# HGRN2 and retention heads of a hybrid decoder step: query sigmoid, exponent differences, chunk states, sample-state additions and rotation waits placed anew

### What is the reference?

```python
f_gate = lb + (1.0 - lb) * jax.nn.sigmoid(hf)
log_f = jnp.log(jnp.maximum(f_gate, F_EPS))
k_hg = (1.0 - lb) * jax.nn.sigmoid(-hf)
# hgrn2_block, q = silu(hq)
b = jnp.cumsum(log_f, axis=1)
decay = jnp.where(causal, jnp.exp(b[:, :, None] - b[:, None, :]), 0.0)
scores = jnp.einsum('bthk,btshk,bshk->bhts', q, decay, k)
o = jnp.einsum('bhts,bshv->bthv', scores, v) + jnp.einsum('bthk,bhkv->bthv', q * jnp.exp(b), s0)
s_new = jnp.exp(b_last)[..., None] * s0 + jnp.einsum('bshk,bshv->bhkv', k * jnp.exp(b_last[:, None] - b), v)
# retention_block
q_r = rotary(heads(rq, RT_HEADS), pos)
k_r = rotary(heads(rk, RT_HEADS), pos) * (RT_DK ** -0.5)
```

### What was edited?

In the HGRN2 groups the exponent differences and the query clamp come ahead of the chunk states. The differences signal one by one. ScalarE takes the query sigmoid ahead of the exponentials. VectorE multiplies the query, adds the sample states, and then waits for the exponentials. Rotations wait only ahead of their last addition. In the retention groups the low sample rows come after the weight split and the key rotation, and the two sample jobs go from slots 12 and 13 to 14 and 15.

```diff
@@ -891,19 +891,23 @@
                 f(Fb[:, 0:T], Fb[:, 0:T], ACT.Copy, scale=OMLB[:, ds(n, 1)]).then_inc(k_ready, 1)
 
             def hg_exponentials(l, p):
-                act.wait_ge(diff_ready, l * HEADS + p + 1)
+                at = (l * HEADS + p) * (len(LEVELS) + 2) + 1
+                act.wait_ge(diff_ready, at)
                 f(T3[:, 0:T], T3[:, 0:T], ACT.Exp)
                 f(EN[:, :], B[:, TP:T], ACT.Exp, scale=-1.0)
                 for n in range(len(LEVELS)):
+                    act.wait_ge(diff_ready, at + n + 1)
                     for z, sign in zip(level_halves(n), (-1.0, 1.0)):
                         f(z, z, ACT.Exp, scale=sign)
+                act.wait_ge(diff_ready, at + len(LEVELS) + 1)
                 f(DQ[:, :], DK[:, :], ACT.Exp)
                 f(DK[:, :], DK[:, :], ACT.Exp, scale=-1.0).then_inc(exps_ready, 1)
 
-            def hg_query(l, p):
+            def hg_query_gate(l, p):
                 act.wait_ge(q_clamped, l * HEADS + p + 1)
                 sigmoid(T1, T, q_sig)
 
+            def hg_query(l, p):
                 act.wait_ge(decays_used, 1 + l * HEADS + p)
                 act.wait_ge(sn_decayed, 1 + l * HEADS + p)
                 f(E[:, 0:T], B[:, 0:T], ACT.Exp).then_inc(e_ready, 1)
@@ -1033,6 +1037,7 @@
                     b()
                 if kind == 0:
                     read_acc(Q, 1, tile + 1, None)
+                    hg_query_gate(l, head)
                     hg_exponentials(l, head)
                 split_hi(0, j + 1, (acc_full, 1 + tile + 2))
                 if kind == 0:
@@ -1235,23 +1240,28 @@
                 nc.vector.tensor_tensor_scan(B[:, 0:T], keep, T3[:, 0:T], 0.0, ALU.mult, ALU.add)
                 dve.drain()
 
+            def hg_query_clamp(l, p):
+                dve.wait_ge(acc_read[1], 1 + l * ACC_TILES + 2 * p + 1)
+                ts(T1[:, 0:T], Q[:, 0:T], CLAMP, None, ALU.max).then_inc(q_clamped, 1)
+
             def hg_exponents(l, p):
 
                 tt(T3[:, 0:TP].rearrange("p (c t) -> p c t", t=C), bcast(B[:, C - 1:TP:C], C),
                    B[:, 0:TP].rearrange("p (c t) -> p c t", t=C), ALU.subtract)
                 tt(T3[:, TP:T].rearrange("p (b t) -> p b t", t=DEC_SEQ), bcast(B[:, TP + DEC_SEQ - 1:T:DEC_SEQ], DEC_SEQ),
-                   B[:, TP:T].rearrange("p (b t) -> p b t", t=DEC_SEQ), ALU.subtract)
+                   B[:, TP:T].rearrange("p (b t) -> p b t", t=DEC_SEQ), ALU.subtract).then_inc(diff_ready, 1)
                 for n, h in enumerate(LEVELS):
                     tt(Z[:, n, :].rearrange("p (b t) -> p b t", t=2 * h), B[:, 0:TP].rearrange("p (b t) -> p b t", t=2 * h),
-                       bcast(B[:, h - 1:TP:2 * h], 2 * h), ALU.subtract)
+                       bcast(B[:, h - 1:TP:2 * h], 2 * h), ALU.subtract).then_inc(diff_ready, 1)
                 tt(DK[:, :].rearrange("p (b t) -> p b t", t=A), B[:, 0:TP].rearrange("p (b t) -> p b t", t=A),
                    bcast(B[:, AT:TP:A], A), ALU.subtract).then_inc(diff_ready, 1)
 
             def hg_query(l, p, j, mixed, steps):
                 n = l * HEADS + p
-
-                dve.wait_ge(acc_read[1], 1 + l * ACC_TILES + 2 * p + 1)
-                ts(T1[:, 0:T], Q[:, 0:T], CLAMP, None, ALU.max).then_inc(q_clamped, 1)
+                dve.wait_ge(q_sig, n + 1)
+                tt(Q[:, 0:T], Q[:, 0:T], T1[:, 0:T], ALU.mult)
+                for step in steps:
+                    step()
                 dve.wait_ge(k_ready, n + 1)
                 dve.wait_ge(exps_ready, n + 1)
                 tt(KE[:, 0:T], Fb[:, 0:T], T3[:, 0:T], ALU.mult)
@@ -1260,15 +1270,11 @@
                     left, _ = level_halves(m)
                     tt(left, left, level_halves(m, Fb[:, 0:TP])[0], ALU.mult)
                 tt(DK[:, :], DK[:, :], Fb[:, 0:TP], ALU.mult)
-                dve.wait_ge(q_sig, n + 1)
-                tt(Q[:, 0:T], Q[:, 0:T], T1[:, 0:T], ALU.mult)
                 dve.drain()
                 for m in range(len(LEVELS)):
                     _, right = level_halves(m)
                     tt(right, right, level_halves(m, Q[:, 0:TP])[1], ALU.mult)
                 tt(DQ[:, :], DQ[:, :], Q[:, 0:TP], ALU.mult)
-                for step in steps:
-                    step()
                 split_lo(0, j)
                 dve.wait_ge(e_ready, n + 1)
                 if mixed is not None:
@@ -1278,23 +1284,23 @@
                 dve.drain().then_inc(ew_ready, 1)
 
 
-            def rotate(c, dst):
+            def rotate(c, dst, before_write=None):
                 tt(halves(T1[0:64, 0:T]), ACC[64:P, c, :, 0:HALF], halves(sinT[64:P, :]), ALU.mult)
                 tt(halves(T1[64:P, 0:T]), ACC[0:64, c, :, 0:HALF], halves(sinT[0:64, :]), ALU.mult)
                 tt(halves(T2[:, 0:T]), ACC[:, c, :, 0:HALF], halves(cosT), ALU.mult).then_inc(acc_read[c], 1)
                 dve.drain()
+                if before_write is not None:
+                    dve.wait_ge(*before_write)
                 tt(dst[:, 0:T], T1[:, 0:T], T2[:, 0:T], ALU.add)
 
-            def rt_key(tile):
+            def rt_key(tile, keys_free=None):
                 dve.wait_ge(acc_full, 1 + tile + 1)
-                rotate(0, KE)
+                rotate(0, KE, keys_free)
 
             def rt_query(l, p, j, tile, mixed):
                 dve.wait_ge(acc_full, 1 + tile + 1)
                 split_lo(0, j)
-                if mixed is not None:
-                    dve.wait_ge(ot_full, mixed)
-                rotate(1, QD)
+                rotate(1, QD, None if mixed is None else (ot_full, mixed))
                 dve.drain()
                 tt(QS[:, TP:T], QD[:, TP:T], tab[:, ds(cols["q_dec"][0] + p * TS, TS)], ALU.mult)
                 nc.vector.tensor_copy(twice(KE), KE[:, TP:T].unsqueeze(1).to_broadcast([P, 2, TS]))
@@ -1420,7 +1426,6 @@
                     last.then_inc(scr_read[bank], 1)
                     bank = 1 - bank
                 dve.drain().then_inc(pts_ready, 1)
-                low_sample_rows(hh)
 
             def rt_b(l, p, scr):
                 hh = l * 2 * HEADS + HEADS + p
@@ -1463,18 +1468,19 @@
                 hgrn_rows = (lambda: low_sample_rows(hh - 1)) if steps else None
                 if kind == 0:
                     hg_gate(l, head, tile, hgrn_rows)
+                    hg_exponents(l, head)
+                    hg_query_clamp(l, head)
                     if b is not None:
                         b()
-                    hg_exponents(l, head)
                     if d is not None:
                         out_gate(hh - 1)
                     hg_query(l, head, j + 1, mixed, steps)
                 else:
+                    rt_key(tile, (tok_ready, hh) if after_hgrn else None)
                     if after_hgrn:
-
                         hgrn_rows()
-                        dve.wait_ge(tok_ready, hh)
-                    rt_key(tile)
+                    if c is not None:
+                        low_sample_rows(hh - 1)
                     if b is not None:
                         b()
                     for step in steps:
@@ -1548,6 +1554,7 @@
                     group(l, p + HEADS + 1, p + 1, 1, rt_stages(l, p), ot0 + 2 + HEADS + 2 * p)
                 a, *others = rt_stages(l, HEADS - 1)
                 a()
+                low_sample_rows((l + 1) * 2 * HEADS - 1)
                 out_gate((l + 1) * 2 * HEADS - 1)
                 for stage_ in others:
                     stage_()
@@ -1636,7 +1643,7 @@
 
 HG_JOBS = 5
 
-RT_SLOTS = ([4, 5, 6], [6, 7, 8, 9, 10], [12], [12, 13], [15, 16], [21, 22], [29])
+RT_SLOTS = ([4, 5, 6], [6, 7, 8, 9, 10], [12], [14, 15], [15, 16], [21, 22], [29])
 
 
 # ---- launch: one core; inputs and outputs as the reference has them ----
```

### Where does the old version spend its time?

One profiled execution on the slowest core, in us unless ns is written; L12 is line 12 of the kernel. 1 busy time (PEld: TensorE's weight loads), 2 busy tenths in 40 slices (PEclk: granted clock), 3 DMA queues, 4 the chain that ended last, 5 costly groups with the idle time before them and its releaser, 6 DMA issues.

```text
span 1725.2 us, 31447 instructions
## 1 busy us (share of the span) xinstructions
PE 1526.9 (89%) x12075; PEld 1231.1 (71%) x12075; DVE 932.1 (54%) x1437; ACT 661.2 (38%) x960; POOL 154.5 (9%) x126
## 2 busy tenths in 40 slices
PE   4688899999699999999967888999897999999994
PEld 3467777767578888788746666777675888887883
DVE  4766655555665555533366666455457555553334
ACT  3644523342353334421154454233326334332213
POOL 2111110000200000000031111000002000000002
PEclk8789989999899999999978999999998999999997
DMA  6122242221123322233321222223031322223321
GB/s 194 42 58 68 74 124 63 87 75 60 53 74 97 97 95 77 74 90 93 89 67 51 75 73 77 80 83 99 27 99 49 98 92 79 97 82 84 89 67 52
DMA packets 175035, 138.05 MB, mean 80 GB/s; under 512 B 5064, under 2 KB 169192, under 8 KB 174776
## 3 DMA queue, kind: packets, MB, share of 16 engines
q1 hardware_dynamic: 168192, 113.46, 22.3%
q0 software_dynamic: 5408, 18.60, 3.9%
q10 hardware_dynamic: 1372, 5.16, 0.9%
HBM read 125.12 MB, written 12.07 MB: 80 GB/s over the span
## 4 chain that ended last, share of the span: by engine, by line
PE 70%; DVE 11%; ACT 8%; DVEq 4%; issue 4%; ACTq 1%; DMA 1%; POOL 0%; SPq 0%
PE ACC L517 60%; DVEq L1285 2%; ACT WH L837 2%; DVE X L1207 1%; PE SCR L552 1%; PE SCR L669 1%; PE OT L639 1%; DVE Fb L1229 1%; PE OT L691 1%; PE SCR L616 1%; DVE WL L1167 1%; DVE Z L1245 1%; ACT Z L899 1%; DVE shared L1372 1%; DMA shared<-in_x_prompt_dram 1%
## 5 line engine op out<-in xcount | busy, mean ns | idle before, releaser
L517 PE MATMUL ACC<-XH,WH 128*128 128x280 f16 x2432 | 500.5, 288 | 69.9 <-DVE XL L1210 43.1
L517 PE MATMUL ACC<-XL,WH 128*128 128x280 f16 x2432 | 499.7, 288 | 0.0
L517 PE MATMUL ACC<-XH,WL 128*128 128x280 f16 x2432 | 498.8, 288 | 0.0
L1167 DVE SCALAR_TENSOR_TENSOR WL<-stage,WH 128x2048 f16<-128x2048 f32 (+1 forms) x116 | 255.5, 2203 | 158.4 <-ACT WH L837 146.7
L517 PEld LDWEIGHTS ACC<-XH,WH 128*128 128x128 f16 x2432 | 240.3, 101 | 137.1 <-DVE XL L1210 45.6
L517 PEld LDWEIGHTS ACC<-XL,WH 128*128 128x128 f16 x2432 | 242.2, 100 | 57.2
L517 PEld LDWEIGHTS ACC<-XH,WL 128*128 128x128 f16 x2432 | 242.2, 100 | 56.9
L837 ACT ACTIVATE WH<-stage 128x2048 f16<-128x2048 f32 (+1 forms) x116 | 204.8, 1765 | 101.8 <-PE ACC L517 86.0
L517 PE MATMUL ACC<-shared,WH 128*128 128x280 f16 x1408 | 225.2, 283 | 0.4 <-issue 0.3
L517 PEld LDWEIGHTS ACC<-shared,WH 128*128 128x128 f16 x1408 | 137.6, 98 | 31.0 <-issue 0.9
L517 PE MATMUL ACC<-shared,WL 128*128 128x280 f16 x704 | 141.4, 283 | 0.0
(11 more groups left out here) (245 smaller groups left out, 1767.9 us busy)
## 6 DMA issues: line engine op xcount, KB each, us to landing
stage<-in_w_in_dram SPq DMA_DIRECT2D x64, 512.0 KB, 5.3
stage<-in_w_a_dram SPq DMA_DIRECT2D x44, 512.0 KB, 4.4
stage<-in_w_b_dram SPq DMA_DIRECT2D x44, 512.0 KB, 4.5
stage<-in_w_down_dram SPq DMA_DIRECT2D x32, 384.0 KB, 3.2
stage<-in_w_down_dram SPq DMA_DIRECT2D x32, 320.0 KB, 3.6
out_dram<-shared POOLq DMA_DIRECT2D x16, 512.0 KB, 3.8
stage<-in_w_o_dram SPq DMA_DIRECT2D x16, 512.0 KB, 4.0
shared<-in_state_hgrn_dram POOLq DMA_DIRECT2D x8, 512.0 KB, 5.7
```

The costliest lines, as they stand in the source:

```text
L517: last = mm(ACC[:, acc, h, 0:HALF], lhs, x[:, xk + k, h * HALF:(h + 1) * HALF], start=begin, stop=end)
L1167: stt(out=WL[:, s, 0:width], in0=stage[:, s, 0:width], scalar=W_SCALE, in1=WH[:, s, 0:width], op0=ALU.mult, op1=ALU.subtract).then_inc(w_l ...
```

### How long did it take before?

| what | before |
|---|---|
| device time, median of 3 (lowest to highest) | 1724.31 us (1724.11 to 1724.82) |
| profiled execution: device time, span | 1726.71 us, 1725.2 us |
| granted TensorE clock, mean over the span | 0.939 |
| busy: PE, DVE, ACT, POOL | 89%, 54%, 38%, 9% |
| chain that ended last: PE, DVE, ACT | 70%, 11%, 8% |
| one rotation operation on DVE (L1282, L1283, L1284, L1286) | 0.74 us |
| query clamp on DVE (L1254) | 0.45 us |
| one WL split on DVE (L1167) alone | 2.29 us |

### What was expected?

The prediction took TensorE to bound the attention part, so that only its stalls there move the time. Its terms, -12.5 + 1.7 - 10 - 2 + 22 + 8, gave +7 us: 1731 us, range 1717 to 1742 us.

### Faster or slower?

The kernel now needs 1.1% more time.

The changed kernel takes 1743.55 us (1739.19 to 1748.51), the kernel before in the same comparison 1724.57 us (1724.11 to 1726.88). The ratio is 1.0108, with a 95% interval of 1.0077 to 1.0139: 1.1% slower, 19 us. The profiled execution of the changed kernel is its quickest, 1739.19 us with a span of 1737.6 us, 12.4 us over the span of before.

What follows compares the result with a forecast made beforehand.

Steps and rivals of the forecast that it cites:

- The late VX: Retention groups: VX ends near 283.8, TensorE reaches slot 14 near 279.4; a 4.5 us stall costs 3.65 us per group, 22 us.
- The clock behind that stall: Retention groups: granted clock at 0.5 for some 4 us of work after the stall, losing another 8 us over six groups.
- HGRN2 and transition groups: HGRN2 groups save 12.5 us through the bank freed early, first groups lose 1.7 us, transition groups gain about 10 us.
- 1.7 us in the first groups: First HGRN2 group of each layer: low weight about 0.85 us later, as exponentials follow the sigmoid; +1.7 us.
- The transition groups: Most of the rotation stalls of 2.4 and 1.6 us goes, with a half-clock stretch; about 10 us over two layers.
- A way to a faster kernel that the forecast named: Retention stalls leave the clock up, HGRN2 stalls of 4 not 6 us lose less to low clock; near 1715 us.
- The chunk states behind the differences: HGRN2 groups: states wait behind differences and clamp; about 3.8 us comes back at slot 22, net 2.1 us saved per group.
- The output projection: In the output projection: a gain of about 2 us.

### Why the direction was right and the size wrong

The main cause: the subtraction of the low sample rows was moved behind the weight split and the key rotation on VectorE. VX, the expanded sample rows that GpSimd makes from its result, became ready 4.4 us after TensorE reached the job that reads it, in each of six retention groups. With this subtraction alone put back the changed kernel fell from 1743.55 to 1711.35 us; with the late subtraction and the moved sample jobs alone added to the kernel before, it rose from 1726.70 to 1752.67 us.

The forecast was 1731 us, 7 us slower, with a range of 1717 to 1742 us; 1743.55 us was measured, 19 us slower.

The step that failed is the price of the half clock. The forecast charged it in one place, behind the stalls for VX (8 us), and credited it behind a stall of the transition groups; for the HGRN2 groups and the output projection it counted none. Over the whole span TensorE worked 111 us at half clock before the change and 137 us after it (135 us in a second trace of the same kernel). In the forecast's terms:

- **The late VX, a stall of 4.5 us in each retention group, 22 us: right in kind, too small in the sum.** The trace shows 4.41 us. The forecast set 3.65 us per group, as small waits were to vanish; they did not. Of the 16 us that a layer's retention groups took longer, waits account for 14.4 us: 11.8 us for VX, and 2.6 us as the waits for the query rotation (0.9 us) and for ScalarE (0.4 us) came in every group in place of one per layer. That is 28.8 us of waits for the two layers, not 22.
- **The clock behind that stall, 8 us: right in kind, too large.** The remaining 1.5 us per layer are clock, 3 us in all. The retention groups took 31.8 us more where 30 us were forecast, so this sum came out by two misses that cancelled. The granted clock is 0.66 from 268 to 270 us, still inside the stall, 0.50 from 270 to 274, and 1.00 from 276 on:

```profile
268.00:270.00 2.00, 0.00 (x0) 0.00 (x0) 1.52 (x4) 0.00 (x0) 1.22 (x1) 0.66 1.16 311
270.00:272.00 2.00, 1.21 (x5) 0.69 (x6) 1.78 (x2) 0.00 (x0) 1.34 (x2) 0.50 0.19 51
272.00:274.00 2.00, 2.00 (x8) 1.46 (x7) 0.81 (x2) 0.00 (x0) 0.00 (x0) 0.50 0.03 10
...
276.00:280.00 4.00, 4.00 (x30) 3.63 (x29) 0.00 (x0) 0.04 (x1) 0.00 (x0) 1.00 0.46 135
```

  These rows are stretches of the changed kernel in us; busy time of PE, its loads, DVE, ACT and POOL, then granted clock, DMA share and GB/s. 0.50 is the lower of the two levels, 1.2 of 2.4 GHz. The Trainium skill, "TensorE: Matmul & The Clock Gate", section "What's actually happening", names these two levels and says the activity of the engine decides between them; this trace agrees, by 0.68 against 0.40 us for a pair of 280-column matmuls.
- **HGRN2 and transition groups, 20.8 us net gain: the sum came out (21.2 us in the profiled execution, 20.4 us with the retention part undone), its terms did not.** For the six HGRN2 groups 12.5 us were forecast, less 1.7 us in the first groups; the trace has 7.3 us, less 0.6 us (7.9 less 1.0 in the second trace). Their waits fell as forecast, the 6 us stall at slot 28 of a group's 32 weight slots gone and one of 3.7 us new at slot 22, behind the chunk states. But TensorE's work at half clock rose there from 28.9 to 50.5 us. The transition groups gained 14.5 us (12.8 in the second trace) where 10 us were forecast: both stalls went, and all of their 11.8 us at half clock (all but 3.4). The agreement of the sum is luck.
- **A way to a faster kernel that the forecast named, that the HGRN2 groups would lose less to the low clock with a stall of 4 us than with one of 6 us: not borne out.** They lost more, by the figures above.
- **The chunk states behind the differences give back 3.8 us per group: right as an account, wrong if read as a separate price.** With the states ahead again and the rest of the HGRN2 part kept, TensorE waited 3.6 us at slot 28 for ScalarE's squares and the kernel took 1712.76 us, against 1706.28 with the states behind. The differences had to run before either the states or the squares; they delay one of the two in both orders.
- **The output projection, 2 us gain: missed.** From the final-state job of a layer's last retention head to the next layer norm the two layers together lost 2.6 us. In layer 0 it took 3.2 us more, in layer 1 0.6 us less, without longer waits for VX (0.41 us there, 1.1 before). In layer 0 the convolution-state job took 6.32 us where it takes 5.02 in layer 1, and the mean granted clock from 395 to 500 us was 0.82 against 0.89 before; a second trace of the same kernel has this loss in layer 1 instead, with 7.50 us for that job, and not in layer 0 (2.5 us lost in all). So this term failed by the clock too.
- **The terms were added up as if the clock that each part leaves were its own.** The HGRN2 and transition parts alone give 1706.28 - 1726.70 = -20.4 us, the retention part alone +26.0 us. Together that is +5.6 us, close to the forecast of 7. The whole change measured +19.0 us by the medians (and 1741.18 - 1727.19 = +14.0 us a second time), each against the kernel before in its own comparison, so 8 to 13 us come on top when both are in. The waits do not carry it: those for VX and for the states are 27.2 and 25.6 us in the full change, and the same in the two kernels with one part each; over the whole span the waits with both are 1.2 us under what the two parts add up to. The clock does. TensorE's work at half clock was 111 us before, 113 us with either part alone, and 137 and 135 us in the two traces with both. In the retention groups it was 19.5 us before, 6.8 us with the HGRN2 and transition parts alone, 19.9 us with the retention part alone, and 25.2 and 24.0 us with both. The mean granted clock says the same: 0.937 to 0.940 for the kernel before and with the retention part alone, 0.940 to 0.946 with it undone, 0.928 to 0.936 for the whole change.

Why the same stalls leave more half clock in one kernel than in another stays open. The traces show where it differs. With the retention part alone the stall of 4.41 us ended at 282.16 us and the clock fell just before its end, so that the half clock was over by 286 us. In the changed kernel, above, it fell two microseconds before the end of the same stall, and more work behind it ran slowly. That the moment of a stall decides this is the likeliest reading; no run tested it by itself. These are the stretches with the retention part alone, columns as above:

```profile
280.00:282.00 2.00, 0.00 (x0) 0.00 (x0) 1.54 (x2) 0.00 (x0) 1.86 (x2) 0.96 0.95 238
282.00:285.00 3.00, 2.84 (x10) 1.89 (x11) 1.64 (x3) 0.00 (x0) 0.70 (x2) 0.50 0.07 22
286.00:290.00 4.00, 4.00 (x30) 3.58 (x27) 0.00 (x0) 0.00 (x0) 0.89 (x1) 1.00 0.46 137
```

A stall for VX is not needed for such a loss either. With the subtraction put back and the sample jobs left at slots 14 and 15, TensorE worked 134.6 us at half clock; with these jobs at 12 and 13 too it was 112.8 us, at waits that differ by 1 us (profiled executions, the first the slowest of its four).

The range was too narrow towards the slower side. It priced the low clock from the kernel before, whose four executions spread over 2.8 us, and took no account of a spread of its own in the changed kernel: 9.3 us, from 1739.19 to 1748.51, with the mean clock from 0.936 down to 0.930. The profiled execution, the quickest, lies inside the range; the median lies 4.4 us above it and 1.6 us outside. In that execution the HGRN2 groups came out 4.1 us above the forecast, the transition groups 4.5 us below, the retention groups 1.8 us above, the output projection 4.6 us above, and 1 us was gained ahead of the mixer.

### What carries over to other kernels?

Where one engine's order feeds another engine which feeds TensorE, follow the whole chain (here VectorE 0.58 us, GpSimd 1.9 us, TensorE) and compare its end with the time at which TensorE reaches the slot: two small operations, which run 5.5 us later against the same TensorE job (behind the split of 2.29 us and four rotation operations), cost 32 us in all. Look for which stall a moved stall turns into before claiming it: freeing one resource early often only shows the next one in line. And measure the parts of a change both alone and undone: on a clock-gated engine, -20.4 and +26.0 us did not sum to the +19.0 us measured. Where a sum comes out right, check its terms one by one in the trace: here two of them missed by 4 us each and cancelled.

### What did the runs show of the hardware?

The collision of VectorE and GpSimd went from one operation to another. Before, the weight split ran beside VX and took 3.88 us; alone it takes 2.29 us. After, VX met the scaling of the sample states, L1433 (L1428 before), which took 2.10 us where it took 0.75 before. The Trainium skill, "SBUF — State Buffer", section "SBUF: two separate sides", says that whichever of the two starts first holds the port pair that VectorE and GpSimd share for its whole instruction, and the other waits, where the VectorE operation has two SBUF inputs or runs in a two-port mode; this trace agrees, with 1.6 and 1.35 us added beside a GpSimd operation of 1.89 us that had started 0.16 and 0.34 us earlier. The collision of the split was not what bounded the kernel: with the row subtraction put back the split takes 3.88 us again, and the kernel is 32 us quicker than the changed one.

A short stall can lose the clock and a longer one keep it. Before the change a stall of 2.42 us in the transition group, which ended at 240.8 us, left the granted clock at 1.00, and one of 1.61 us, which ended at 253.9 us, had 0.50 behind it until 259.8 us:

```profile
241.00:244.00 3.00, 3.00 (x26) 2.32 (x25) 2.32 (x5) 1.91 (x1) 0.61 (x1) 1.00 0.05 16
...
254.00:256.00 2.00, 2.00 (x9) 1.27 (x10) 1.02 (x3) 0.00 (x0) 0.00 (x0) 0.50 0.86 248
```

The second stall came 0.7 us after a run of sixteen 4-column matmuls (L639, 1.95 us), the first behind 280-column ones. Whether those or the moment of the stall made the difference was not tested. Half clock also came with no stall ahead of it. In the first retention group before the change TensorE waited for nothing from 279 to 290 us, and the clock was at 0.50 behind another such run of 4-column matmuls, which ended at 287.15 us:

```profile
283.00:287.00 4.00, 4.00 (x28) 3.62 (x29) 2.61 (x4) 0.00 (x0) 0.55 (x1) 1.00 0.84 230
287.50:290.50 3.00, 3.00 (x15) 1.95 (x13) 0.40 (x1) 2.73 (x4) 0.00 (x0) 0.50 0.60 178
```

The clock alone moves the time of the same code. The six HGRN2 groups are the same in the changed kernel and in the three kernels that alter only its retention part. TensorE's waits in them were 25.6 or 25.7 us in all five traces of these kernels, its work at half clock 45.8 to 57.9 us, and the six groups took from 261.4 to 267.1 us.
